# Sixth conv product, band matrices in thirds, contiguous norm writes and earlier-staged chunk states in a hybrid decoder layer on eight cores

## The chip, the cores and the metric

The kernel is one program that runs on all 8 cores of one Trainium2 chip, each core with its own share of the input. The metric is the device time of the slowest core in microseconds (us), lower is better. One core has five engines that run at the same time, each with its own instruction queue: TensorE (PE, its weight loads PEld), VectorE (DVE), ScalarE (ACT), GpSimd (POOL) and SyncE (SP, which here only issues transfers). They meet through semaphores, and transfers run on 16 DMA engines.

## The reference

One inference step of one decoder layer, on 4 new sequences of 2048 positions and 128 running sequences of 4 new tokens each, width 2048:

```python
def mixer(h, ...):
    proj = h @ w_in
    z, xbc, dt, cf_a, cf_g = jnp.split(proj, [s1, s2, s3, s4], axis=-1)
    xbc, ssd_buf = causal_dwconv(xbc, ssd_buf0, ssd_conv_w, ssd_conv_b)   # width 4
    xs, Bm, Cm = jnp.split(jax.nn.silu(xbc), ...)
    y, ssm = ssd_scan(xh, dt, A, Bm, Cm, ssm0)          # chunked recurrence, 32 heads
    y = y + d_skip[:, None] * xh
    y = rmsnorm(y.reshape(b, l, SSD_WIDTH) * jax.nn.silu(z), ssd_norm_w)
    u = cf_a * jax.nn.sigmoid(cf_g)
    u, cf_buf = causal_dwconv(u, cf_buf0, cf_conv_w, cf_conv_b)           # width 31
    u = jax.nn.silu(layernorm(u, cf_ln_w, cf_ln_b))
    return jnp.concatenate([y, u], axis=-1) @ w_out, ssm, ssd_buf, cf_buf

x = x + mixer(rmsnorm(x)); x = x + conv_ffn(rmsnorm(x)); y = rmsnorm(x)
```

The new states (recurrent state, last rows of each convolution) are outputs too.

## The kernel before

A core takes half of one new sequence (1024 positions and a halo) and 16 running sequences. Activations lie with features on the 128 partitions. A *strip* is 128 output features of a projection: 16 products per column tile, three tiles (t = 0, 1, 2) per strip, all in `gemm` (L491). Weights come in units of one strip through four buffers `wsl`, loaded by POOL (`loads`, L1596), as far ahead as the argument of `loads` allows and once the strip four units earlier has been multiplied.

**Stage 1** ends at about 447 us of the profile. It normalises the input, computes the prefix of the sequence up to the core's half, and the strips of x, B, C with their short convolution. Once per strip SP writes the last rows (`o_x`, L1771). Behind the 13th of these SP issues one DRAM-to-DRAM copy of the untouched rows of the old convolution state (`o_cf_old`, L1773). `dt_sums_m` multiplies the tables of the decays after the second main strip; its last product is `decq` (L552), which waits for VectorE's `rhs_q`.

**Stage 2** is one loop of 16 rounds s. Each round multiplies the gate strip and the value strip of the wide convolution (tiles `cg`, `ca`, six in all), and then convolves the strip of the round before (`conv`). The convolution of width 31 is done on TensorE: the product u is written to DRAM as [128 features x 8 phases] (`u_write`), read back with 16 features x 8 phases on the partitions (`u_read`, into `ush`), and multiplied by 5 band matrices per group g of 16 features, 40 matrices `band` in all, L710. VectorE builds `band` from the weights `wband` and a mask in one instruction (L1427). The 16 running sequences need their 30 old rows beside the new tokens: POOL loads the old rows (`hist_load`) and adds the new tokens to them (`new_tokens`, L1670), and the convolution waits for that sum. ScalarE adds the bias (`vph`, L1076 and L1077), SP writes the result to DRAM and reads it back as features (`v_write`, `v_read`, into `mixcf`).

Between the tiles lie the pieces of the scan, in an order written out by hand (`PIECES`). Every engine calls `point()` at the same places of the loop, six per round beside the gate and value tiles and four beside the convolution's groups, and does its own part of the next entry. One chunk of one head group takes four points: `p1` (transposes, segment sums, L629 to L639), `p2` (output from the state and state increment, L669 and L673), an empty one, and `p3` (output of the chunk, L648 and L651). The state `hst` of a head group is scaled by POOL (L1628) and increased by VectorE (L1399), and ScalarE casts it for the next chunk (L1045), all three in `p2`. Beside them run `ml` and `sm` for the running sequences' states: load (`h0_load`, L1780), cast (L1053), scaling on POOL (L1644), two products (L684, L688), addition (L1408), output (`o_sssm`, L1794). There are three buffers `h0f`; in `sm` SP issues the output of state n, then waits for it to have landed and loads state n + 3 into the same buffer.

**Stage 3** multiplies the 16 gate strips z. ScalarE squares the 16 convolved features (L1105), VectorE sums them, TensorE sums over partitions (`lns`, L744, at strip 1), VectorE makes mean and variance. At strips 7 to 14 two features each are normed: VectorE subtracts and multiplies into `lnt` (L1479, L1481), ScalarE applies scale, bias and silu and writes `mixcf` (`norm_cf`, L1112). There `lnt` is ordered by phase h and then by block m, and `mixcf` by block and then by phase, so:

```python
mixcf[:, q, 2:1026].rearrange("p (m h) -> p h m", h=PH)   # out, step 8 elements of bf16
v[:, :, 1:129]                                            # in, contiguous f32
```

After the two features comes the strip's gating: VectorE's product (L1485), ScalarE's square and weighting (L1120, L1121), POOL's running sum (L1699).

**Stage 4** is the output projection, which starts when the last feature is normed and its two weight units are there, and then the gated MLP, to the end; the change touches only the look-ahead of its first weights.

## Time and profile before

| | us |
|---|---|
| time of the kernel, median of 3 runs | 2575.35 (2573.96 to 2576.97) |
| the profiled execution's own time | 2567.73 |
| its span on the slowest core (core 1) | 2566.7 |
| the other cores' spans | 2544.6 to 2562.1 |
| TensorE busy in the span | 2271.5 (88%) |
| VectorE, ScalarE, GpSimd busy | 1259.0, 985.1, 599.1 |

The profile is one execution, on the slowest core. "Busy" is the time in which an engine had at least one instruction in work; TensorE's products overlap, so its count of products times their mean is more than its busy time. The granted clock (PEclk) is that of TensorE as a share of 2.4 GHz; where it is granted only half, 1.2 GHz, the same products take twice as long. Idle time ahead of an instruction is shown in brackets with what ended it.

### The profile page before, as it was taken

The numbers are of one execution on the slowest core, as the hardware profiler recorded it, in microseconds if no ns is written. First come the engines' busy times: TensorE is split into PE (matmuls) and PEld (weight loads), VectorE is DVE, ScalarE is ACT, GpSimd is POOL, SyncE is SP. The second block draws the span as 40 slices with busy tenths as digits, with TensorE's granted clock in tenths as the row PEclk, the third lists the DMA queues.
The fourth block names the chain that finished last, engine by engine and source line by source line (L and its number), as shares of the span: only waits on it lengthen the run. The fifth ranks groups of instructions, "written<-read, shape, count | busy, mean of one in ns | idle before, by whom it ended". The sixth has DMA issues, their size and how long they took to land.

```text
span 2566.7 us, 39581 instructions; the slowest of 8 cores (2544.6 to 2566.7 us)
## 1 busy us (share of the span) xinstructions
PE 2271.5 (88%) x14556; PEld 1410.7 (55%) x14556; DVE 1259.0 (49%) x1649; ACT 985.1 (38%) x1942; POOL 599.1 (23%) x766
## 2 busy tenths in 40 slices
PE   5899989788888887786569998999999999999995
PEld 3576556445454444453336665666666666666663
DVE  3687445566565555555533335544441134432456
ACT  3675545333334333357750001544430034420443
POOL 0000000554544545412122122101101110111223
PEclk9999999888898888798879999999999999999997
DMA  9553374477687886722125544544444444435813
GB/s 210 118 121 51 62 118 66 108 121 110 128 121 116 114 112 128 111 47 42 30 55 119 108 106 71 88 76 77 70 65 74 71 81 77 74 54 82 135 27 140
DMA packets 168604, 236.44 MB, mean 92 GB/s; under 512 B 76832, under 2 KB 113824, under 8 KB 168352
## 3 DMA queue, kind: packets, MB, share of 16 engines
q0 software_dynamic: 61136, 137.73, 36.0%
q1 hardware_dynamic: 107280, 96.20, 16.4%
q8 instruction: 119, 1.95, 0.3%
q14 instruction: 69, 0.57, 0.1%
HBM read 332.35 MB, written 42.64 MB: 146 GB/s over the span
## 4 chain that ended last, share of the span: by engine, by line
PE 70%; DVE 9%; DMA 7%; ACT 6%; issue 5%; POOL 3%; SPq 0%; DVEq 0%; ACTq 0%; POOLq 0%
PE pb L491 50%; PE pb L816 10%; DVE work L1427 3%; PE pb L710 3%; ACT arena L1112 3%; DMA o_sssm<-work 2%; PE pb L836 1%; DMA arena<-d_u 1%; DVE work L1479 1%; DMA o_x<-work 1%; DMA work<-st_ssm 1%; DVE arena L1565 1%; PE pb L651 1%; DVE work L1314 1%; POOL work L1748 1%
## 5 line engine op out<-in xcount | busy, mean ns | idle before, releaser
L491 PE MATMUL pb<-arena,wsl 128*128 128x360 bf16 (+6 forms) x10080 | 1623.6, 323 | 108.8 <-ACT work L1130 32.4
L491 PEld LDWEIGHTS pb<-arena,wsl 128*128 128x128 bf16 x10080 | 990.3, 99 | 724.8 <-issue 171.5
L1314 DVE SCALAR_TENSOR_TENSOR work<-work,prm_s 128x1120 f32<-128x1120 bf16 (+2 forms) x304 | 415.9, 1370 | 459.0 <-ACT work L1202 325.6
L816 PE MATMUL pb<-arena,wsl 128*128 128x360 bf16 (+1 forms) x1728 | 265.9, 317 | 0.5 <-DVE arena L1555 0.5
L1186 ACT CAST work<-pb 128x362 bf16<-128x362 f32 (+1 forms) x172 | 79.3, 465 | 418.6 <-PE pb L491 403.2
L816 PEld LDWEIGHTS pb<-arena,wsl 128*128 128x128 bf16 x1728 | 169.0, 98 | 97.1 <-issue 0.8
L1540 DVE TENSOR_TENSOR arena<-arena,pb 128x360 f32<-128x360 f32 (+2 forms) x144 | 75.2, 531 | 228.3 <-PE pb L816 202.6
L1596 POOL DMA_DIRECT2D wsl<-w_up x86 | 45.6, 530 | 481.3 <-PE pb L491 452.4
L710 PE MATMUL pb<-arena,work 128*128 128x209 bf16 x640 | 88.5, 303 | 72.2 <-POOL arena L1670 72.2
L1644 POOL TENSOR_TENSOR work<-work,arena 128x512 f32<-128x512 f32 x64 | 75.7, 1183 | 219.0 <-ACT work L1053 210.2
L710 PEld LDWEIGHTS pb<-arena,work 128*128 128x128 bf16 x640 | 68.9, 116 | 94.6 <-issue 88.1
L1202 ACT ACTIVATE work<-work,prm_s 128x1120 f32<-128x1120 bf16 x86 | 113.8, 1325 | 15.2 <-ACT work L1194 8.4
L1524 DVE TENSOR_TENSOR work<-pb,work 128x362 f32<-128x362 f32 (+2 forms) x48 | 25.7, 536 | 158.4 <-PE pb L491 135.7
L1596 POOL DMA_DIRECT2D wsl<-w_in x92 | 49.3, 540 | 226.8 <-PE pb L568 119.5
L1191 ACT CAST work<-pb 128x296 bf16<-128x296 f32 x86 | 35.1, 408 | 172.1 <-PE pb L491 163.8
L1427 DVE TENSOR_TENSOR work<-work,cmb 128x5120 bf16<-128x5120 bf16 x16 | 95.4, 5963 | 0.0
L1596 POOL DMA_DIRECT2D wsl<-w_down x64 | 33.8, 529 | 256.4 <-PE pb L816 198.0
L1162 ACT ACTIVATE work<-arena 128x1090 f32<-128x1090 f32 x15 | 16.7, 1113 | 194.2 <-DVE arena L1528 194.2
L1076 ACT ACTIVATE work<-pb,prm_s 128x129 bf16<-128x129 f32 x128 | 47.5, 371 | 113.4 <-PE pb L710 113.3
L1619 POOL TENSOR_TENSOR work<-dAl,cmb 114x912 bf16<-114x912 bf16 (+1 forms) x40 | 90.0, 2250 | 0.0
L1384 DVE SCALAR_TENSOR_TENSOR arena<-arena,prm_s,pb 128x114 bf16<-128x114 bf16 (+1 forms) x160 | 41.6, 322 | 89.7 <-PE pb L651 86.4
L1030 ACT ACTIVATE arena<-pb 114x456 f32<-114x456 f32 (+1 forms) x76 | 38.9, 553 | 114.6 <-PE pb L639 114.5
(219 smaller groups left out, 2325.2 us busy)
## 6 DMA issues: line engine op xcount, KB each, us to landing
wsl<-w_in POOLq DMA_DIRECT2D x92, 512.0 KB, 6.5
wsl<-w_up POOLq DMA_DIRECT2D x86, 512.0 KB, 5.3
work<-st_ssm SPq DMA_DIRECT2D x64, 256.0 KB, 4.1
o_sssm<-work SPq DMA_DIRECT2D x64, 256.0 KB, 4.6
wsl<-w_out POOLq DMA_DIRECT2D x32, 512.0 KB, 6.7
wsl<-w_down POOLq DMA_DIRECT2D x32, 352.0 KB, 5.0
arena<-xT SPq DMA_DIRECT2D x20, 448.0 KB, 8.2
arena<-xT SPq DMA_DIRECT2D x16, 545.0 KB, 5.0
```

Source lines behind the costliest of these rows:

```text
L491: x = pe.matmul(pb[bank][:, 0:n], lhsT=w[:, k, :], rhs=rhs(k), start=(first and k == 0), stop=(last and k == nk - 1))
L710: x = pe.matmul(pb[BANK[key]][:, o:o + MO], lhsT=band[:, 5 * g + d, :], rhs=ush[:, g, NSEQ + 3 - d:NSEQ + 3 - d + MO], start=(d == 0), sto ...
L816: x = pe.matmul(pb[b][:, 0:n], lhsT=w[:, k, :], rhs=gv[:, half * nb + k, a:a + n], start=(half == 0 and k == 0), stop=(half == 1 and k == ...
L1112: x = act.activation(out=out, in_=in_, func=AF.Silu, scale=pcf[:, q, 0:1], bias=pcf[:, q, 1:2])
L1186: act.copy(out=pre_f[pi][:, p0:p0 + n], in_=pb[b][:, 0:n]).then_inc(*act_wrote.post(("up", st, t)))
L1202: act.activation(out=acc_f[w_][:, 0:FLEN], in_=pre_f[n_ % 4][:, 2:FPRE], func=AF.Identity, scale=pffn[:, st, 2:3], bias=pffn[:, st, 3:4]). ...
L1314: x = dve.scalar_tensor_tensor(out=dst[:, 0:n], in0=src[:, i:i + n], scalar=w[:, i:i + 1], in1=dst[:, 0:n], op0=ALU.mult, op1=ALU.add)
L1427: dve.tensor_tensor(out=band.rearrange("p j (c h) -> p j c h", h=PH), in0=wband.rearrange("p (j h) -> p j h", h=PH).unsqueeze(2).to_broadc ...
L1540: dve.tensor_tensor(out=x1[:, o, a:a + n], in0=x1[:, o, a:a + n], in1=pb[BANK[("dn", hf, o, t)]][:, 0:n], op=ALU.add).then_inc(*dve_wrote. ...
L1596: pool.dma_start(out=wsl[i % NSLOT][:, 0:nk * 128], in_=src[s, :, k0 * 128:(k0 + nk) * 128]).then_inc(*w_landed[i % NSLOT].post(i))
L1619: x = pool.tensor_tensor(out=heads(Rb[part][0:rows, 0:8 * rows]), in0=d[0:rows, c, 8 * g:8 * g + 8].unsqueeze(2).to_broadcast([rows, 8, ro ...
L1644: pool.tensor_tensor(out=heads(h0f[n_ % NH0]), in0=heads(h0f[n_ % NH0]), in1=decq[:, c, 8 * g:8 * g + 8].unsqueeze(2).to_broadcast([128, 8 ...
```

## The change

- *New tokens by a sixth product.* In `conv`, each group of 16 features gets one more product of 16 columns with the same first band matrix, which adds the new tokens' share to the places of the running sequences. POOL's `new_tokens` is gone; the convolution waits for the old rows, the read-back and the band.
- *Band in thirds.* `build_band` makes 14, 13 and 13 of the 40 matrices, one part at each tile of the round, after the first of the tile's two points. `wband` has two buffers and is loaded one round further ahead, behind the six points of a round.
- *Norm written contiguously.* `norm_cf` orders its elements as `mixcf` does, and so reads `lnt` with a step of 145 f32 elements.
- *Chunk states a point apart.* POOL's scaling of `hst` moves from `p2` to `p1`, ScalarE's cast from `p2` to `p3`.
- *Old state copied later.* The copy of the old rows moves from stage 1 to the end of SP's part of stage 2.
- Also: the write of the convolved rows is issued by ScalarE in `conv` and no longer by SP; SP loads state n + 2 after the output of state n, for which it waits for the landing of output n - 1; the product `decq` and its exponential come after the third main strip; the partition sums of the mean are taken at strip 3 (VectorE's mean at strip 4); the look-ahead of the weight loads in stages 3 and 4 grows by two units.

```diff
--- before
+++ after
@@ -218 @@
-    n_e, n_a, n_d, n_c, n_b, n_f = 16480, NK * TM * 2, 8 * NW * 2, NK * NW * 2, NK * NV * 2, 12992
+    n_e, n_a, n_d, n_c, n_b, n_f = 16480, NK * TM * 2, 8 * NW * 2, NK * NW * 2, NK * NV * 2, 13120
     arena = sb("arena", [128, (n_e + n_a + n_d + n_c + n_b + n_f) // 2], BF16)
@@ -309 @@
     band = RW.take(40 * 128, BF16).rearrange("p (j c) -> p j c", j=40)
-    wband = RW.take(320, BF16)
+    wband = [RW.take(320, BF16), RF.take(320, BF16)]
     vph = RW.take(PH * MV, BF16).rearrange("p (g m) -> p g m", g=8)
@@ -547 @@
             pe.matmul(pb[7][:, 0:NCH * H], lhsT=ones_f[0:CH, :], rhs=dA, start=True, stop=True).then_inc(*mm_done.post("decC"))
+        def decay_q():
             E.wait_ge(dve_wrote, "rhs_q")
@@ -620 @@
             main_strip(s)
+            if s == ORDER[2]:
+                decay_q()
@@ -698 @@
         def conv(s):
-            E.wait_ge(dve_wrote, ("band", s))
+            E.wait_ge(dve_wrote, ("band", s, 2))
+            E.wait_ge(hist_in, s)
             E.wait_ge(ush_in, s)
-            E.wait_ge(pool_wrote, ("unew", s))
             for t in range(4):
@@ -708 @@
                         x = pe.matmul(pb[BANK[key]][:, o:o + MO], lhsT=band[:, 5 * g + d, :], rhs=ush[:, g, NSEQ + 3 - d:NSEQ + 3 - d + MO], start=(d == 0), stop=(d == 4))
+                        if d == 0:
+                            pe.matmul(seqs(pb[BANK[key]][:, o + 133:o + 213], 5)[:, :, 0], lhsT=band[:, 5 * g, :], rhs=ush[:, g, 0:NSEQ], start=False, stop=False)
                 x.then_inc(*mm_done.post(key))
@@ -736 @@
                 gemm(key, n, w, lambda k: hTm[:, k, c0:c0 + n], NK, *more)
-            if i == 1:
+            if i == 3:
                 for t, (c0, n) in enumerate(VT):
@@ -905 @@
                 act.activation(out=out[0:rows, 0:NCH, :].rearrange("p c h -> p (c h)"), in_=pb[bank][0:rows, 0:NCH * H], func=AF.Exp).then_inc(*act_wrote.post(name))
+        def decay_q():
             E.wait_ge(mm_done, "decq")
@@ -1019 @@
                 dt_exps()
+            if n_ == 3:
+                decay_q()
         silu_main(23)
@@ -1039 @@
                 item_1(g, c, CH)
-            elif what == "p2":
+            elif what == "p3":
                 if c < NCH - 1:
@@ -1076 @@
                 x.then_inc(*act_wrote.post(("cc", s, t)))
+                if t == 3:
+                    if s > 1:
+                        E.wait_ge(cf_in, s - 2)
+                    E.wait_ge(act_wrote, ("cc", s, 3))
+                    act.dma_start(out=d_v[s % 2].rearrange("(g q) m -> q g m", g=8), in_=vph).then_inc(*vph_out.post(s))
                 if s < NK - 1:
@@ -1107 @@
             v = lnt[q % 2].rearrange("p (h m) -> p h m", h=PH)
-            for out, in_ in ((mixcf[:, q, 0:2].unsqueeze(2), v[:, 6:8, 0:1]), (mixcf[:, q, 2:1026].rearrange("p (m h) -> p h m", h=PH), v[:, :, 1:129]),
-                             (mixcf[:, q, 1026:NW].rearrange("p (q h) -> p h q", h=4), v[:, 4:8, 129:MV])):
+            for out, in_ in ((mixcf[:, q, 0:2].unsqueeze(2), v[:, 6:8, 0:1]), (mixcf[:, q, 2:1026].rearrange("p (m h) -> p m h", h=PH), v[:, :, 1:129].rearrange("p h m -> p m h")),
+                             (mixcf[:, q, 1026:NW].rearrange("p (q h) -> p q h", h=4), v[:, 4:8, 129:MV].rearrange("p h q -> p q h"))):
                 x = act.activation(out=out, in_=in_, func=AF.Silu, scale=pcf[:, q, 0:1], bias=pcf[:, q, 1:2])
@@ -1420 @@
-        def build_band(s):
-            E.wait_ge(wband_in, s)
-            if s > 0:
-                E.wait_ge(mm_done, ("cc", s - 1, 3))
-            dve.tensor_tensor(out=band.rearrange("p j (c h) -> p j c h", h=PH), in0=wband.rearrange("p (j h) -> p j h", h=PH).unsqueeze(2).to_broadcast([128, 40, 16, PH]),
-                              in1=same_b.unsqueeze(1).unsqueeze(3).to_broadcast([128, 40, 16, PH]), op=ALU.mult).then_inc(*dve_wrote.post(("band", s)))
+        def build_band(s, part):
+            j0, j1 = (0, 14, 27, 40)[part:part + 2]
+            if part == 0:
+                E.wait_ge(wband_in[s % 2], s)
+                if s > 0:
+                    E.wait_ge(mm_done, ("cc", s - 1, 3))
+            dve.tensor_tensor(out=band[:, j0:j1, :].rearrange("p j (c h) -> p j c h", h=PH), in0=wband[s % 2].rearrange("p (j h) -> p j h", h=PH)[:, j0:j1, :].unsqueeze(2).to_broadcast([128, j1 - j0, 16, PH]),
+                              in1=same_b.unsqueeze(1).unsqueeze(3).to_broadcast([128, j1 - j0, 16, PH]), op=ALU.mult).then_inc(*dve_wrote.post(("band", s, part)))
...
         for s in range(NK):
-            if s > 0:
-                build_band(s - 1)
             for t, (c0, n) in enumerate(main_tiles(0)):
                 point()
+                if s > 0:
+                    build_band(s - 1, t)
                 n_ = 3 * s + t
@@ -1454 @@
                     point()
-        build_band(NK - 1)
+        for t in range(3):
+            build_band(NK - 1, t)
         for t in range(4):
@@ -1483 @@
             dve.tensor_tensor(out=yg[i % 2], in0=zs[i % 2], in1=xcx[:, i, :], op=ALU.mult).then_inc(*dve_wrote.post(("yg", i)))
-            if i == 2:
+            if i == 4:
                 for t, (c0, n) in enumerate(VT):
@@ -1621 @@
         def piece(what, g, c=None):
-            if what == "p2":
+            if what == "p1":
                 E.wait_ge(act_wrote, ("hstb", g, c))
...
                 pool.tensor_tensor(out=heads(hst[:, g, :]), in0=heads(hst[:, g, :]), in1=decC[:, c, 8 * g:8 * g + 8].unsqueeze(2).to_broadcast([128, 8, HP]), op=ALU.mult).then_inc(*pool_wrote.post(("hst", g, c)))
+            elif what == "p2":
                 E.wait_ge(mm_done, ("seg", g, c, 1))
@@ -1653 @@
         def band_load(s):
-            if s > 0:
-                E.wait_ge(dve_wrote, ("band", s - 1))
-            pool.dma_start(out=wband, in_=w_cf[s]).then_inc(*wband_in.post(s))
+            if s > 1:
+                E.wait_ge(dve_wrote, ("band", s - 2, 2))
+            pool.dma_start(out=wband[s % 2], in_=w_cf[s]).then_inc(*wband_in[s % 2].post(s))
...
-        def new_tokens(s):
-            E.wait_ge(hist_in, s)
-            E.wait_ge(ush_in, s)
-            at = ush[:, :, MU:MS].rearrange("p g (q w) -> p g q w", w=5)[:, :, :, 4]
-            pool.tensor_tensor(out=at, in0=at, in1=ush[:, :, 0:NSEQ], op=ALU.add).then_inc(*pool_wrote.post(("unew", s)))
         band_load(0)
+        band_load(1)
         for s in range(NK):
...
                 hist_load(s - 1)
-                band_load(s)
             loads(NPS + 24 + 2 * s + NSLOT)
...
                 point()
+            if 0 < s < NK - 1:
+                band_load(s + 1)
             if s > 0:
-                new_tokens(s - 1)
                 for t in range(4):
...
         hist_load(NK - 1)
-        new_tokens(NK - 1)
         for at in left:
...
         for i in range(NK):
-            loads(NPS + 56 + i + NSLOT)
+            loads(NPS + 56 + min(i + 2, NK) + NSLOT)
             E.wait_ge(act_wrote, ("sqz", i))
@@ -1700 @@
         for o in range(NK - 1):
-            loads(first + 2 * o + NSLOT)
+            loads(first + 2 * o + 2 + NSLOT)
             E.wait_ge(act_wrote, ("sq2", o))
@@ -1769 @@
             sp.dma_start(out=o_x[s], in_=stx[n_ % 2]).then_inc(*stx_out[n_ % 2].post(s))
-            if n_ == 12:
-                sp.dma_start(out=o_cf_old, in_=st_cf_old).then_inc(*old_out.post(0))
@@ -1792 @@
                 sp.dma_start(out=o_sssm[c, :, g * 512:(g + 1) * 512], in_=h0f[n_ % NH0]).then_inc(*h0_out[n_ % NH0].post(n_))
-                h0_load(n_ + NH0)
+                if n_ > 0:
+                    h0_load(n_ - 1 + NH0)
@@ -1814 @@
             sp.dma_start(out=ush[:, :, 0:MU], in_=d_u[s % 2].rearrange("(g q) m -> q g m", g=8)).then_inc(*ush_in.post(s))
-        def v_write(s):
-            if s > 1:
-                E.wait_ge(cf_in, s - 2)
-            E.wait_ge(act_wrote, ("cc", s, 3))
-            sp.dma_start(out=d_v[s % 2].rearrange("(g q) m -> q g m", g=8), in_=vph).then_inc(*vph_out.post(s))
@@ -1844 @@
                     point()
-                v_write(s - 1)
         u_read(NK - 1)
...
                 piece(*p)
-        v_write(NK - 1)
         v_read(NK - 1)
+        sp.dma_start(out=o_cf_old, in_=st_cf_old).then_inc(*old_out.post(0))
         for e in stage_end:
...
         for o in range(NK):
```

## Rows read from the trace of the kernel before

**Rows 1.** Busy time by stretch: PE, PEld, DVE, ACT, POOL, clock, DMA share, GB/s.
```profile
450.00:1080.00 630.00, 515.50 (x3177) 305.59 (x3177) 367.83 (x545) 230.94 (x621) 321.50 (x325) 0.87 0.73 117
...
1104.00:1155.00 51.00, 51.00 (x330) 32.11 (x329) 32.22 (x23) 32.15 (x40) 8.71 (x6) 1.00 0.25 44
...
1172.00:1314.00 142.00, 78.22 (x399) 41.92 (x397) 70.27 (x40) 109.22 (x89) 24.29 (x17) 0.80 0.18 30
```

**Rows 2.** Waits of TensorE, 384 to 1104 us: total us, times, longest.
```profile
PE pb L710 <- POOL arena L1670: 72.2, 16, 8.0
PE pb L684 <- ACT work L1053: 26.9, 8, 4.1
```

**Rows 3.** Busy time by stretch: the 15 rounds from band to band, and one.
```profile
475.14:1077.49 602.35, 494.12 (x3046) 292.82 (x3043) 353.26 (x522) 219.05 (x597) 305.69 (x297) 0.87 0.74 118
594.92:630.87 35.95, 31.36 (x221) 19.20 (x220) 24.06 (x37) 14.53 (x42) 15.83 (x29) 0.95 0.74 108
```

**Rows 4.** Chain that ended last, 860 to 950 us: start, us, what.
```profile
872.70 6.34 DVE work L1427
...
884.49 12.58 DMA o_sssm<-work
...
897.14 4.38 DMA work<-st_ssm
```

**Rows 5.** SP's own waits, 450 to 1104 us: total us, times, longest.
```profile
SPq L95 <- DMA o_sssm<-work: 281.2, 61, 12.2
```

**Rows 6.** TensorE in order of time: start, us, what, [idle before <-releaser].
```profile
238.23 0.61 PE L560 MATMUL pb<-cmb,work 128*128 128x128 bf16 x8
238.68 7.59 PE L491 MATMUL pb<-arena,wsl 128*128 128x365 bf16 x48
...
619.37 1.58 PE L710 MATMUL pb<-arena,work 128*128 128x209 bf16 x10 [4.31 <-POOL arena L1670]
...
626.63 1.08 PE L710 MATMUL pb<-arena,work 128*128 128x209 bf16 x10
627.54 0.39 PE L629 MATMUL pb<-cmb,arena 128*114 128x128 bf16 x4
```

**Rows 7.** End of stage 1, in order of time, and one transfer's landing.
```profile
382.70 0.84 ACT L954 CAST work<-pb 128x365 bf16<-128x365 f32 x2 [16.31 <-DMA o_x<-work]
...
383.31 16.97 PE L491 MATMUL pb<-arena,wsl 128*128 128x368 bf16 x95 [10.37 <-ACT work L954]
...
o_cf_old<-st_cf_old SPq DMA_DIRECT2D x1, 3328.0 KB, 28.9
```

**Rows 8.** TensorE in order of time, the decay product.
```profile
262.56 2.04 PE L552 MATMUL pb<-arena,ones_f 64*128 64x512 f32 x2 [4.20 <-DVE arena L1325]
```

**Rows 9.** Groups of instructions, 1104 to 1330 us: shapes, busy us, mean ns.
```profile
L1112 ACT ACTIVATE arena<-work,prm_s 128x1024 bf16<-128x1024 f32 x8 | 39.3, 4917 | 0.0
...
L1121 ACT ACTIVATE arena<-work,prm_s 128x1090 bf16<-128x1090 f32 x16 | 19.1, 1193 | 0.0
...
L1112 ACT ACTIVATE arena<-work,prm_s 128x64 bf16<-128x64 f32 x8 | 5.1, 638 | 0.0
```

**Rows 10.** Groups of VectorE's instructions, 450 to 1104 us.
```profile
L1445 DVE TENSOR_TENSOR arena<-pb,work 128x392 bf16<-128x392 f32 x16 | 13.6, 852 | 0.6 <-ACT arena L1037 0.6
...
L1450 DVE TENSOR_TENSOR arena<-pb,work 128x296 bf16<-128x296 f32 x16 | 10.9, 684 | 16.6 <-PE pb L491 16.5
```

**Rows 11.** One normed strip, in order of time.
```profile
1187.45 1.09 ACT L1120 ACTIVATE work<-work 128x1090 f32<-128x1090 f32 x1
...
1194.09 5.36 ACT L1112 ACTIVATE arena<-work,prm_s 128x2 bf16<-128x2 f32 x3 [4.10 <-DVE work L1481]
1195.37 1.37 DVE L1481 TENSOR_TENSOR arena<-arena 128x1160 f32<-128x1160 f32 x1
...
1205.20 1.09 ACT L1120 ACTIVATE work<-work 128x1090 f32<-128x1090 f32 x1
```

**Rows 12.** TensorE at the start of the output projection.
```profile
1321.16 15.01 PE L491 MATMUL pb<-arena,wsl 128*128 128x362 bf16 x80 [10.73 <-DMA wsl<-w_out]
```

More of the change, by code:

```diff
@@ L415, in build_program @@
     hist_in = Signal(nc, "hist_in", 16)
-    wband_in = Signal(nc, "wband_in", 16)
+    wband_in = [Signal(nc, "wband_in%d" % i, 16) for i in range(2)]
     uph_out = Signal(nc, "uph_out", 16)
@@ L432, in build_program @@
     stage_end = {e: Signal(nc, "stage_end_" + e) for e in ("act", "dve", "pool")}
-    signals = [mm_done, act_wrote, dve_wrote, pool_wrote, cm_in, prm_in, wdt_in, histx_in, histf_in, wlast_in, hist_in, wband_in, uph_out, ush_in, vph_out, cf_in, *w_landed, *x_in[0], *x_in[1], *x_in[2], *xr_in,
+    signals = [mm_done, act_wrote, dve_wrote, pool_wrote, cm_in, prm_in, wdt_in, histx_in, histf_in, wlast_in, hist_in, *wband_in, uph_out, ush_in, vph_out, cf_in, *w_landed, *x_in[0], *x_in[1], *x_in[2], *xr_in,
                *h0_in, *h0_out, *stx_out, stc_out, *stf_out, pssm_out, old_out, y_out, *stage_end.values()]
```

## The prediction, made before the change was built

> **What bounds the kernel now.** I read the profile from the coarse to the fine: busy time by stretch, then what TensorE waited for, then one round of the loop, then single waits. [rows 1] are stretches of the span. In the scan-and-convolution stage (450 to 1080 us) TensorE is busy 515.5 of 630 us at a mean granted clock of 0.87, so about 115 us are waits and a further part is work done at 1.2 instead of 2.4 GHz after them. In the norm stretch (1172 to 1314 us) it is busy 78 of 142 us while ScalarE is busy 109. Between the two (1104 to 1155) and in everything after the output projection has started TensorE is full, so only five places can give time: the end of the first stage, the decay product in it, the loop, the norm, and the start of the output projection.
>
> [rows 2] are the waits of TensorE in the loop. The convolution's first product (L710) waits 72.2 us in 16 waits for POOL's addition of the new tokens (L1670), a product of the sampled states (L684) 26.9 us for ScalarE's cast. [rows 3]: the 15 rounds from band build to band build take 602.35 us, 40.16 us each; the round from 594.92 is among the shortest, with 35.95 us. [rows 4] show what stands behind two of these waits. The band build holds VectorE for 6.34 us in one piece. An output of a sampled state takes 12.58 us to land, and because SP waits for that landing before it issues the next load, the load (4.38 us) and all that SP has behind it come late; ScalarE's cast, POOL's scaling and POOL's addition follow in order, and the convolution last. SP spends 281.2 us of the loop on such landings [rows 5].
>
> **The change, part by part.** *The loop.* The floor of one round comes from the round of 594.92. Its one long wait is the 4.31 us ahead of the convolution, and the ten products behind it take 1.58 us where an undisturbed group starts at 626.63 and hands over at 627.54, 0.91 us later [rows 6]. Some 4 us after the wait run at half rate, so about 2 us are lost to the clock. 35.95 - 4.31 - 2 = 29.6 us. The sixth product adds 8 of 16 columns to each round. No row has this shape. Below, it is bounded by nothing; above, by an ordinary product of the group, 0.091 us. The nearest row is eight 128-column transposes that start at 238.23 and hand over at 238.68, 0.056 us each [rows 6]: 8 x 0.056 = 0.45 us per round. Floor: about 30 us.
>
> What of the 10 us above the floor goes? The addition on POOL is gone, so the convolution no longer stands behind POOL's queue; it waits for the third of the band (built ahead of the last gate product on VectorE), the history and the read-back of the activations. The read-back is issued after SP's second point, and SP now waits for the landing of the previous output, not of the one just issued, so it comes well within the gate products of the round. The three band parts leave VectorE blocked for 6.34/3 = 2.1 us at a time. POOL's state scaling moves a point ahead and ScalarE's state cast a point back, which takes the cast out of the way of the sampled state's cast (the 26.9 us). The band's weights are loaded a round ahead, behind the points, so POOL's weight loads no longer wait for the band. The write of the convolved rows moves from SP to ScalarE's queue: 16 issues, each behind work that ScalarE itself has just done, with a wait for a read-back that is a round old; behind it stands only the next strip's tanh, and ScalarE is the least busy engine here [rows 1].
>
> Something stays. A state load now starts three points ahead of its use instead of five (less the landing). A point lasts 3 us at the floor, so the lead is some 9 us against 4.38 us for the load when it is undisturbed; when the output ahead of it needs 12.58 us the two are 17 us, as long as the five points from that output. VectorE is busy 353.26/15 = 23.6 us per round [rows 3], 79% of the floor, in order. I take a remainder of 2.5 us, a quarter of what is lost today, between 0 and about 6 (the wait for POOL replaced in most rounds by one for a load). Round: 32.5 us. Gain: 15 x (40.16 - 32.5) = **115 us**, with ends 150 and 60. The first round and the tail behind the last band have hardly any of these waits removed: 0.
>
> The Trainium skill ("Trainium Kernel Development and Optimization", Key Constraints) says that transfers issued from SP, ScalarE and POOL run on the same 16 DMA engines, and that spreading them saves only issue time. This speaks against the moved write: by it the move alone would give no landing time back, and I count none.
>
> *The end of the first stage.* The copy of the old state needs 28.9 us and four small outputs queue behind it; ScalarE waits 16.31 us for one, and TensorE 10.37 us for ScalarE [rows 7]. After that 95 products take 16.97 us, 0.179 each, against 7.59/48 = 0.158 at full rate [rows 6]: 2 us more. Gain **12.5 us**. The copy itself moves to the start of the gate stage, where DMA is busy a quarter of the time [rows 1] and four weight buffers hold 30 us of work, loaded earlier than now since the look-ahead grows by two. I cost it at nothing; without that cover, three loads 3 us late each would be 9 us.
>
> *The decay product* waits 4.20 us for VectorE [rows 8]; two strips later that input is long there. With the clock behind it and the product at full rate: **6 us** (4 to 7).
>
> *The norm.* Each of the 16 features has a 1024-element ACTIVATE of 4.92 us where 1090 contiguous elements take 1.19 us; its 64-element partner takes 0.64 us [rows 9]. Afterwards the write is contiguous and the read strides by 580 bytes. A strided read by ScalarE from SBUF is in no row. Bounds: 1.19 us if it costs nothing, 4.92 us if it costs as much as the strided write. The nearest row is VectorE's strided read, 0.852 us for 392 columns and 0.684 for 296, 1.75 ns per element with 0.17 us of start [rows 10]; for 1024 that makes 2.0 us. I take 2.0, nearest in kind, and 0.2 us less for the small one. One strip is two features: from one square to the next 1205.20 - 1187.45 = 17.75 us, the first of its ACTIVATEs starting 6.64 us into it [rows 11]; the other 11.1 us are two features with a gate tile each, 5.55 us apiece. With 2.0 us such a pair takes 5.55 - 2.92 - 0.2 = 2.4 us. VectorE then comes late: its second feature is ready 1195.37 + 1.37 - 1187.45 = 9.3 us into the strip (until now hidden). Strip: 9.4 + 2.4 = 11.8, say 11.9 us, above TensorE's 48 x 0.158 = 7.6 us. Eight strips: 8 x 5.85 = **47 us**; 54 at 1.19 us (strip 11.0), 0 at 4.92.
>
> The Trainium skill ("Advanced Engine Details and Errata", SBUF Cachelines) says that accesses which each hit another 16-byte line pay a penalty. The old write and the new read both do so; by it the gain could vanish, which is rival B below.
>
> The later mean (two strips) changes nothing: it is needed only in strip 5, and TensorE does the same products.
>
> *Output projection.* It waits 10.73 us for its first weights [rows 12]. Loading two units earlier, they land two strips ahead; the last normed feature is then the next late thing, a microsecond or so after TensorE is free. Gain **9 us** (8 to 12).
>
> **Sum.** 115 + 12.5 + 6 + 47 + 9 = 189.5 us. The profiled execution took 2567.73 us (span 2566.7), so 2378; the median of the runs shown is 2575.35, 7.6 us above it, so the forecast is **2386 us**.
>
> **Rivals.** *A, the loop finds another bound.* State loads come late (lead of three points, DMA already busy 0.74 of the loop [rows 3] with the same bytes in less time), or VectorE's in-order queue does. A round of 36 us gives 62 us instead of 115: 2439. For it: landings of 12.58 us; against: these are single ones, and weights are a round ahead. *B, the strided read costs what the strided write did.* No gain in the norm: 2433. Against: VectorE's strided read is much cheaper per element. *C, all goes well*: round 30.5, read at 1.19, weights 12: 2386 - 30 - 7 - 3 = 2346. *D, the other side, slower than before:* the read would have to cost far more than the write. The other gains of 142 us are eaten when a strip takes 17.75 + 142/8 = 35.5 us, that is with an ACTIVATE of some 13.8 us, 13 ns per element, three times the write. *E, the change does nothing to the order*: the convolution waits for its read-back as long as for POOL, and the round keeps 39 us: 2386 + 98 = 2484.
>
> **Chances.** Forecast (rounds of 31 to 34.5 us, read below 2.6 us) 0.50, A 0.22, B 0.10, C 0.10, D 0.03, E 0.05. Range 2340 to 2470: it takes in C, the forecast's own bounds (2355 to 2425), B and A's main part. A measurement of this kernel tells about 0.2% from no change: faster 0.96, same 0.01, slower 0.03.
>
> **What the profile after would show.** Right: TensorE's wait for L1670 gone and no wait above 2 us at most convolutions; rounds of 31 to 34 us with a granted clock above 0.92; band parts of about 2 us; the norm's 1024-element ACTIVATE at 2 us, strips of 12 us with VectorE the releaser of the second; no wait for the copy at the end of the first stage nor for the first output weights. Wrong: TensorE waiting for the sampled state's cast in most rounds with the load as its releaser (A), an ACTIVATE of 4 us or more (B, D), or the convolution's first product waiting for the read-back (E).

## The result and the profile after

| | before | after |
|---|---|---|
| median of four runs | 2574.65 us (2569.94 to 2576.97) | 2446.66 us (2437.46 to 2453.34) |
| profiled execution (span) | 2567.73 (2566.7) us | 2437.46 (2436.1) us |
| mean granted clock of the cores | 0.939 to 0.944 | 0.964 to 0.968 |

After is 0.9503 of before, 95% interval 0.9467 to 0.9538: 128 us less, where 189 were forecast. Some executions of any of these kernels take some per cent longer, with a lower granted clock on the cores of one die or both; the times and ratios below leave them out, and the one profile of such an execution, e6's, is read on the cores of the other die.

TensorE's list in order of time shows where each stretch begins (start, us; the releaser in brackets): the decay product, the gate stage (z), the sums of the output projection.

```profile
264.25 1.12 PE L554 MATMUL pb<-arena,ones_f 64*128 64x512 f32 x2
...
1021.01 29.71 PE L491 MATMUL pb<-arena,wsl 128*128 128x362 bf16 x192 [1.20 <-ACT work L1087]
...
1198.89 5.11 PE L491 MATMUL pb<-arena,wsl 128*128 128x362 bf16 x32 [1.49 <-ACT arena L1136]
1203.83 2.00 PE L763 MATMUL pb<-work,ones_f 128*128 128x362 f32 x6
```

POOL's first product of the loop:

```profile
431.33 1.70 POOL L1638 TENSOR_TENSOR work<-dAh,cmb 114x912 bf16<-114x912 bf16 x1
```

Before, that product started at 452.40, the gate stage at 1103.81 and the sums at 1336.01. So 21.1 us came ahead of the loop, 82.8 - 21.1 = 61.7 us in it, 132.2 - 82.8 = 49.4 us between the gate stage's start and the sums, and the rest of the span, 1230.7 us before and 1232.3 after, gave nothing (1.6 us more). That adds to the 130.6 us between the spans; the loop is where the forecast's 115 us shrank. These are the slowest cores of the two executions, core 1 before and core 0 after.

Busy time by stretch of the kernel after (us; PE, PEld, DVE, ACT, POOL, clock, DMA share, GB/s): the 15 rounds from first band part to first band part, the start of the gate stage, and the norm; they answer to [rows 1, 3].

```profile
456.63:996.71 540.08, 463.00 (x3156) 278.93 (x3153) 359.66 (x550) 213.69 (x592) 332.54 (x278) 0.93 0.83 131
...
1021.00:1072.00 51.00, 50.99 (x329) 32.11 (x330) 32.71 (x21) 33.56 (x42) 11.96 (x9) 1.00 0.75 131
1088.00:1190.00 102.00, 75.40 (x410) 42.88 (x408) 71.24 (x41) 69.24 (x89) 24.50 (x16) 0.87 0.27 44
```

A round takes 540.08/15 = 36.0 us; it was 40.16, and 32.5 was forecast. DMA was busy 0.74 of the loop and is busy 0.83, with the same transfers in less time. The copy of the old state now lies at the start of the gate stage, DMA 0.75 there instead of 0.25, and TensorE is full all the same.

What was waited for in the loop (427 to 1021 us: total us, times, longest), of TensorE and ScalarE and then of SP, answering to [rows 2, 5]:

```profile
ACT work L1063 <- DMA work<-st_ssm: 114.5, 25, 13.4
...
PE pb L688 <- ACT work L1063: 55.5, 16, 8.1
...
PE pb L714 <- DVE work L1445: 5.8, 4, 1.6
PE pb L714 <- DMA arena<-st_cf: 5.5, 1, 5.5
```

```profile
SPq L95 <- DVE work L1423: 247.2, 63, 16.0
...
SPq L95 <- DMA o_sssm<-work: 55.3, 20, 7.9
```

L1063 is ScalarE's cast of a sampled state, L688 the product that reads it, L714 the convolution. The convolution's wait for POOL is gone; the product of the sampled states waits twice as long as before (26.9 us), and ScalarE waits 114.5 us for the loads of these states where it waited 12.3. SP's waits for the landings of these states' outputs fell from 281.2 to 55.3 us. The chain that ended last (start, us, what) is threaded with the loads, 28.9% of it in the loop, which [rows 4] had with 4.38 us:

```profile
488.24 0.69 DVE work L1423
489.43 18.41 DMA work<-st_ssm
507.97 0.63 ACT work L1063
508.74 0.60 PE pb L688
...
594.72 0.69 DVE work L1423
595.90 17.21 DMA work<-st_ssm
613.19 0.63 ACT work L1063
```

In six places the same chain goes through the landing of an output, 7.9 to 13.2 us, that SP awaits before it issues a load: the wait of the kernel before is shorter, not gone. SP's own list around the second load (start, us that the issue itself took) shows the read-back `arena<-d_u` issued right behind it, and the next output's issue held up for 6.40 us, where the median issue takes 0.34:

```profile
595.90 0.85 SPq L1791 DMA_DIRECT2D work<-st_ssm  x1
596.91 1.92 SPq L1828 DMA_DIRECT2D arena<-d_u  x1
602.86 6.40 SPq L1805 DMA_DIRECT2D o_sssm<-work  x1
```

The norm by groups (shapes, xcount, busy us, mean ns), answering to [rows 9], and one strip, answering to [rows 11]:

```profile
L1127 ACT ACTIVATE arena<-work,prm_s 128x1024 bf16<-128x1024 f32 x8 | 17.1, 2140 | 0.0
...
L1127 ACT ACTIVATE arena<-work,prm_s 128x64 bf16<-128x64 f32 x8 | 3.8, 481 | 0.0
```

```profile
1112.32 1.09 ACT L1135 ACTIVATE work<-work 128x1090 f32<-128x1090 f32 x1
...
1112.51 1.30 DVE L1504 TENSOR_TENSOR work<-work,arena 128x1090 f32<-128x1090 f32 x1 [3.62 <-ACT work L1145]
...
1113.63 2.54 POOL L1712 TENSOR_TENSOR work<-work 128x1090 f32<-128x1090 f32 x1 [9.67 <-ACT work L1135]
...
1113.72 3.67 DVE L1498 TENSOR_TENSOR work<-arena 128x1160 f32<-128x1160 bf16 x1
...
1118.78 1.36 DVE L1498 TENSOR_TENSOR arena<-arena 128x1160 f32<-128x1160 bf16 x1
...
1118.96 2.80 ACT L1127 ACTIVATE arena<-work,prm_s 128x2 bf16<-128x2 f32 x3 [4.10 <-DVE work L1500]
...
1122.02 2.76 ACT L1127 ACTIVATE arena<-arena,prm_s 128x2 bf16<-128x2 f32 x3
...
1125.04 1.10 ACT L1135 ACTIVATE work<-work 128x1090 f32<-128x1090 f32 x1
```

The strip takes 1125.04 - 1112.32 = 12.7 us instead of 17.75.

### The profile page after: what moved, and what is told of

Read it like the earlier page. It is cut to its first block, busy times and chain, and to the rows that moved or that the text cites. A ratio compares the mean times of both kernels' runs of the same rounds, so it can differ in the third digit from the quotient of the medians.

```text
span 2436.1 us, 39932 instructions; the slowest of 8 cores (2420.1 to 2436.1 us)
## 1 busy us (share of the span) xinstructions
PE 2230.5 (92%) x14684; PEld 1395.4 (57%) x14684; DVE 1274.1 (52%) x1681; ACT 942.6 (39%) x1944; POOL 626.7 (26%) x750
## 4 chain that ended last, share of the span: by engine, by line
PE 71%; DMA 13%; DVE 6%; ACT 4%; POOL 3%; issue 2%; SPq 0%; ACTq 0%; DVEq 0%; POOLq 0%
PE pb L491 53%; PE pb L822 11%; DMA work<-st_ssm 7%; DMA o_sssm<-work 3%; ACT arena L1127 2%; PE pb L714 2%; PE pb L842 1%; DMA arena<-xT 1%; DVE work L1498 1%; POOL work L1638 1%; DMA arena<-d_u 1%; POOL work L1761 1%; DVE arena L1584 1%; DMA arena<-st_cf 1%; POOL work L1664 1%
## 5 line engine op out<-in xcount | busy, mean ns | idle before, releaser
L491 PE MATMUL pb<-arena,wsl 128*128 128x360 bf16 (+6 forms) x10080 | 1615.8, 322 | 53.4 <-ACT work L1145 15.2
L1638 POOL TENSOR_TENSOR work<-dAl,cmb 114x912 bf16<-114x912 bf16 (+1 forms) x40 | 106.3, 2659 | 0.0
L1063 ACT CAST work<-work 128x512 bf16<-128x512 f32 x64 | 39.9, 624 | 122.9 <-DMA work<-st_ssm 114.5
L714 PE MATMUL pb<-arena,work 128*128 128x209 bf16 x640 | 72.6, 258 | 14.9 <-DVE work L1445 5.8
L1399 DVE SCALAR_TENSOR_TENSOR arena<-arena,prm_s,pb 128x114 bf16<-128x114 bf16 (+1 forms) x160 | 41.7, 323 | 71.0 <-PE pb L655 71.0
L688 PE MATMUL pb<-work 128*64 128x512 bf16 x64 | 27.1, 424 | 55.5 <-ACT work L1063 55.5
L1269 DVE SCALAR_TENSOR_TENSOR arena<-arena,prm_s 128x224 bf16<-128x224 f32 (+2 forms) x176 | 59.4, 416 | 34.6 <-ACT arena L895 34.6
L1423 DVE TENSOR_TENSOR work<-work,pb 128x512 f32<-128x512 f32 x64 | 43.7, 683 | 63.7 <-PE pb L692 47.9
```

Source lines behind the costliest of these rows:

```text
L491: x = pe.matmul(pb[bank][:, 0:n], lhsT=w[:, k, :], rhs=rhs(k), start=(first and k == 0), stop=(last and k == nk - 1))
L714: x = pe.matmul(pb[BANK[key]][:, o:o + MO], lhsT=band[:, 5 * g + d, :], rhs=ush[:, g, NSEQ + 3 - d:NSEQ + 3 - d + MO], start=(d == 0), sto ...
L1269: x = dve.scalar_tensor_tensor(out=dst[:, k, a:a + n], in0=xst[j % NXS][:, k, 0:n], scalar=pn[:, k, 0:1], in1=rst0[j % 2][:, 0:n], op0=ALU ...
L1638: x = pool.tensor_tensor(out=heads(Rb[part][0:rows, 0:8 * rows]), in0=d[0:rows, c, 8 * g:8 * g + 8].unsqueeze(2).to_broadcast([rows, 8, ro ...
```

## Experiments

Theory 1: the loop is held by the lead of the state loads. With three buffers, and SP no longer waiting for the output it has just issued, a load starts three points ahead of its use instead of five. Its rivals: the DMA engines are so full that a load lands late whenever it is asked for (2), or VectorE's in-order queue takes the place of POOL's (3). All ratios are of the kernel before on the same chip; the changed kernel has 0.9503, and 0.9483 in a second measurement (e5), and differences to it below go by 0.949, the mean of the two, unless e5 is named. Three chips served: one for e1 to e4, one for e5 to e8, one for e9 to e12. One per cent is 26 us. The round is the mean from band to band in the profiled execution; the last columns are TensorE's waits in the loop, us in total on the slowest core.

| kernel | ratio (95%) | round, us | cast of the sampled state | read-back | other |
|---|---|---|---|---|---|
| before | 1 | 40.2 | 26.9 | | POOL 72.2 |
| changed | 0.9503 (0.9467, 0.9538) | 36.0 | 55.5 | 3.4 | |
| e5 changed again | 0.9483 (0.9451, 0.9516) | 36.0 | 52.6 | 4.1 | |
| e1 old load order | 0.9498 (0.9472, 0.9523) | 35.4 | 29.9 | 20.2 | |
| e2 four buffers | 0.9311 (0.9286, 0.9337) | 32.4 | 2.7 | 13.5 | |
| e4 new tokens by POOL | 0.9768 (0.9742, 0.9794) | 40.7 | 55.7 | | POOL 57.7 |
| e7 chunk points back | 0.9518 (0.9484, 0.9552) | 37.1 | 69.4 | 3.2 | |
| e9 sixth product alone | 0.9867 (0.9835, 0.9898) | 37.5 | 32.8 | 33.5 | |
| e10 band whole | 0.9498 (0.9478, 0.9517) | 35.8 | 0 | 0 | VectorE 40.4 |
| e8 four buffers, early subtract | 0.9280 (0.9255, 0.9305) | 34.4 | 0 | 46.5 | |
| e11 and reads earlier | 0.9194 (0.9178, 0.9210) | 31.7 | 0.5 | 4.0 | |
| e12 and five buffers | 0.9197 (0.9179, 0.9214) | 31.7 | 0 | 4.4 | |

**e5, the changed kernel again,** without an edit, as a reference on the chip of e6 to e8.

> The changed kernel itself once more, on the chip of the other experiments, so that they have a reference there. Expected: its ratio of before, 0.950, and a loop of 35 to 36 us a round.

Both came so: 0.9483 and rounds of 36.0 us.

**e1, the old load order.**

```diff
-                if n_ > 0:
-                    h0_load(n_ - 1 + NH0)
+                h0_load(n_ + NH0)
```

> The changed kernel with one thing put back: SP, having issued the output of a sampled state, waits for that output's landing and issues the load into the same buffer at once (five points ahead of its use), instead of the load of the buffer freed one output earlier (three points ahead). Theory 1, the shorter lead is what holds the loop at 37 us a round: TensorE's wait for the sampled state's cast (55.5 us in the changed kernel's loop) falls under 25 us and the kernel gets faster, by 15 to 40 us. Rival, the swap was a gain and loads are late for other reasons: SP waits 200 us and more for landings of outputs again, the reads of the convolution's input that stand behind them come late, TensorE's waits in the loop grow and the kernel is 10 to 40 us slower.

The time is that of the changed kernel, which neither expectation had. Each came half true: the wait for the cast fell to 29.9 us, not under 25, and SP waited 373.5 us for landings, so that the reads behind it came late and the convolution waited 20.2 us for them. The swap of the load alone exchanges one delay for the other.

**e2, four buffers.**

```diff
-NH0 = 3
+NH0 = 4
...
-    h0f = [RW.take(512) for _ in range(NH0)]
+    h0f = [RW.take(512) for _ in range(3)] + [mixcf[:, 15 - i, 0:1024].bitcast(F32) for i in range(NH0 - 3)]
...
+            if NH0 - 3 > NK - 1 - s:
+                i = 3 + NK - 1 - s
+                E.wait_ge(h0_out[i], max(n for n in range(len(H0S)) if n % NH0 == i))
```

> The changed kernel with a fourth buffer for sampled states, laid in a row of the feature buffer that is written only at the end of the loop (its write then waits for the last output). Loads start five points ahead again, and SP still does not wait for the output just issued. Theory 1, the lead: TensorE's wait for the cast of the sampled state falls from 55.5 us to under 15, ScalarE's wait for the load from 150 us to under 40, the loop loses about 2.5 us a round and the kernel takes about 2410 us (35 us less). Theory 2, the DMA engines are full (0.80 of the loop) and every load lands late however early it is asked for: the waits stay above 40 us, the time moves by less than 8 us. Theory 3, VectorE's in-order queue is the bound: the wait for the load goes but another one, for VectorE, takes its place; less than 10 us gained.

Theory 1 holds. The waits of the loop in this kernel (total us, times, longest):

```profile
PE pb L714 <- DMA arena<-d_u: 13.5, 8, 4.0
...
PE pb L688 <- ACT work L1063: 2.7, 1, 2.7
...
ACT work L1063 <- DMA work<-st_ssm: 15.1, 5, 5.3
...
ACT work L1063 <- DMA arena<-st_ssm: 6.1, 4, 3.8
```

The wait for the cast went from 55.5 to 2.7 us, a round from 36.0 to 32.4 us, and the kernel from 0.949 to 0.931 of before, some 46 us. The DMA share of the loop rose to 0.89 at the same time (the row below), so 0.83 had not been the limit, which speaks against theory 2; no wait for VectorE grew to take the place, which speaks against 3. The loads land no sooner than in the changed kernel (median 6.6 us against 4.8, the longest 15.5 against 19.2); they are issued earlier.

```profile
454.45:940.40 485.95, 448.66 (x3156) 276.72 (x3153) 368.52 (x550) 213.25 (x592) 319.53 (x278) 0.96 0.89 145
```

**e3, the strided write.** The norm's two reads and writes as they were.

```diff
-(mixcf[:, q, 2:1026].rearrange("p (m h) -> p m h", h=PH), v[:, :, 1:129].rearrange("p h m -> p m h")),
+(mixcf[:, q, 2:1026].rearrange("p (m h) -> p h m", h=PH), v[:, :, 1:129]),
```

> The changed kernel with the norm's write strided and its read contiguous again, all else as changed. If the whole gain of the norm stretch is that instruction: ACTIVATE of 1024 elements back at 4.9 us from 2.1, strips at 17 to 18 us from 12.7, kernel 35 to 45 us slower (about 2487). If other edits of that stretch (the later mean, earlier weights) made a part of it: strips of 15 to 16 us and under 30 us slower.

Measured 0.9625 (0.9600, 0.9650), some 34 us slower than the changed kernel; ACTIVATE back at 4.9 us, the strip at 1107.26 - 1089.51 = 17.75 us:

```profile
1089.51 1.09 ACT L1135 ACTIVATE work<-work 128x1090 f32<-128x1090 f32 x1
...
1096.14 5.37 ACT L1127 ACTIVATE arena<-work,prm_s 128x2 bf16<-128x2 f32 x3 [4.10 <-DVE work L1500]
...
1101.72 5.34 ACT L1127 ACTIVATE arena<-arena,prm_s 128x2 bf16<-128x2 f32 x3
...
1107.26 1.09 ACT L1135 ACTIVATE work<-work 128x1090 f32<-128x1090 f32 x1
```

Eight strips are 8 x 5.0 = 40 us in the trace; the 34 us have an uncertainty of some 11. The whole gain of the strips is that one instruction; the later mean has no part in it.

**e4, the new tokens by POOL.**

```diff
+            E.wait_ge(pool_wrote, ("unew", s))
...
-                        if d == 0:
-                            pe.matmul(seqs(pb[BANK[key]][:, o + 133:o + 213], 5)[:, :, 0], ...)
...
+                new_tokens(s - 1)
...
```

> The changed kernel with the sixth product left out and POOL adding the new tokens again ahead of each convolution; all else as changed. If the convolution's wait for POOL was a cost of its own: TensorE waits 40 to 70 us for that addition again and the kernel is 25 to 60 us slower. Rival, that wait only stood in for the late read-back of the activations and for the other late transfers (the read-back now takes 15.2 us from issue, 7.0 before): the kernel is within 8 us of the changed one, and the waits for the cast of the sampled state shrink by what the wait for POOL takes.

The wait for POOL was a cost of its own: 57.7 us of it are back, the waits for the cast are as long as in the changed kernel, and the two add up.

```profile
PE pb L715 <- POOL arena L1689: 57.7, 15, 5.1
PE pb L688 <- ACT work L1062: 55.7, 12, 6.0
```

The clock between the bands falls from 0.93 to 0.86, a round takes 40.7 us, as in the kernel before, and the kernel is some 70 us slower than the changed one, more than the 25 to 60 expected. Without the sixth product everything else that was done to the loop gives nothing in it.

**e9, the sixth product alone,** in the kernel before.

```diff
-            E.wait_ge(pool_wrote, ("unew", s))
...
+                        if d == 0:
+                            pe.matmul(seqs(pb[BANK[key]][:, o + 133:o + 213], 5)[:, :, 0], ...)
...
-                new_tokens(s - 1)
...
```

> The kernel before with one part of the change alone: the sixth product in place of POOL's addition of the new tokens. If the wait for POOL (72.2 us in the loop of the kernel before) was a cost of its own: it goes, the clock behind it comes back, and this kernel is 60 to 90 us faster than before, that is most of the 128 us that the whole change gave. Rival, the convolution then waits for other late work (the band built in one piece of 6.3 us, the read-back behind SP's waits for landings): under 35 us faster.

It is 34 us faster (26 to 42), far from the 60 to 90 of the first expectation and at the edge of the rival's "under 35". The wait for POOL went, and the waits behind it came forward:

```profile
PE pb L710 <- DMA arena<-d_u: 33.5, 13, 5.6
PE pb L684 <- ACT work L1055: 32.8, 13, 3.8
```

Removed from the changed kernel the product costs 70 us, alone it gives 34: what it is worth depends on how early SP's reads and loads are, and the gains of the parts are no terms of a sum.

**e7, the chunk state's points.**

```diff
-            if what == "p1":
+            if what == "p2":
                 E.wait_ge(act_wrote, ("hstb", g, c))
...
-            elif what == "p3":
+            elif what == "p2":
                 if c < NCH - 1:
```

> The changed kernel with POOL's scaling of the chunk state and ScalarE's cast of it back at the point where they were. If the move took the cast out of the way of the sampled state's cast, as the forecast said: TensorE's wait for the sampled cast grows from 55 to 75 us or more and the kernel is 10 to 30 us slower. Rival, the sampled cast waits for its load alone, whatever stands ahead of it: within 6 us.

The wait for the cast grew from e5's 52.6 to 69.4 us, short of the 75 expected, and a round by 1.1 us, 17 us in the profiles; but the profiled execution of e7 was 12 us above its median. ScalarE now waits 71.0 us in 32 waits for VectorE's addition (L1414) ahead of the chunk state's cast, a wait that e5 doesn't have. Of the time, 9 us slower than e5, the intervals leave open anything from some 3 us faster to 21 us slower. The trace speaks for the first expectation; the time can't settle it.

**e10, the band in one stretch.**

```diff
-                if s > 0:
-                    build_band(s - 1, t)
+                if s > 0 and t == 0:
+                    for part in range(3):
+                        build_band(s - 1, part)
```

> The changed kernel with the three parts of the band built one behind the other ahead of the first gate product, as one stretch of some 6.5 us on VectorE. If that stretch was one of the loop's costs: TensorE and ScalarE wait for VectorE's work behind it, rounds a microsecond or more longer, 10 to 30 us slower. Rival, VectorE has the slack in that place (busy two thirds of the loop) and the convolution no longer waits for the last third (9.5 us in six waits): within 8 us, or a few us faster.

The time is the same, but not for the rival's reason. TensorE now waits for VectorE's work behind the band instead, and the sampled states are so late anyway that their loads are in time: its waits (first three rows) and ScalarE's.

```profile
PE pb L642 <- DVE work L1423: 40.4, 15, 4.7
...
PE pb L677 <- ACT work L1042: 20.3, 11, 3.8
...
PE pb L652 <- DVE work L1393: 10.4, 6, 2.5
...
ACT work L1063 <- DMA work<-st_ssm: 21.6, 13, 3.6
```

Either delay alone holds the round at 36 us. What the thirds are worth where the loads come early wasn't tried.

**e6, the copy in the first stage.**

```diff
+            if n_ == 12:
+                sp.dma_start(out=o_cf_old, in_=st_cf_old).then_inc(*old_out.post(0))
...
-        sp.dma_start(out=o_cf_old, in_=st_cf_old).then_inc(*old_out.post(0))
```

> The changed kernel with the copy of the old state put back into the first stage. By the forecast's term: ScalarE waits 16 us for a small output at the end of the stage, TensorE 10 us for ScalarE, the loop starts 12 to 13 us later and the kernel is 12 us slower. Rival, the copy costs the same wherever it lies, since the gate stage then gives back what it now pays: within 3 us.

Measured 0.9517 (0.9481, 0.9552), 9 us slower than e5, with an interval of the difference from about 4 us faster to 21 slower: not settled by the time. The waits at the end of the stage are back in full; on core 0 (total us, times, longest)

```profile
ACT work L962 <- DMA o_x<-work: 16.2, 1, 16.2
...
PE pb L491 <- ACT work L962: 10.3, 1, 10.3
```

and the loop starts there at 445.01 us, in e5's core 0 at 430.91: 14.1 us later. On the other cores of this die it starts 7.8, 13.9 and 9.8 us later, 11.4 on the mean of the four. That the gate stage pays something for the copy isn't in the trace: TensorE is full over it.

**e8, the early subtraction,** with four buffers: VectorE centres and scales the next strip's first feature ahead of this strip's gate product.

```diff
-                for q in (2 * (i - 7), 2 * (i - 7) + 1):
+                for q in [0, 1, 2] if i == 7 else [q for q in (2 * (i - 7) + 1, 2 * (i - 7) + 2) if q < NK]:
```

> The kernel with four state buffers, and in the norm VectorE centres and scales the first feature of the next strip before this strip's gate product instead of behind it. If a strip of 12.7 us is a ring of VectorE and ScalarE in turn (ScalarE waits 4.1 us for VectorE, VectorE 3.6 us for ScalarE): strips of 9 to 10 us and 18 to 25 us less than with four buffers alone. Rival, VectorE's subtraction beside POOL's sum (3.67 us instead of 1.36) only moves to another place: strips of 11 us or more, under 12 us less.

The strip is as expected, ScalarE's wait 1.0 instead of 4.1 us:

```profile
1093.24 2.82 ACT L1127 ACTIVATE arena<-arena,prm_s 128x2 bf16<-128x2 f32 x3 [1.04 <-DVE arena L1500]
...
1096.32 1.10 ACT L1135 ACTIVATE work<-work 128x1090 f32<-128x1090 f32 x1
```

The next square is at 1106.04: strips of 9.7 us. The kernel gained 8 us over e2 instead of the 18 to 25 expected (by the intervals from 1 us lost to 17 gained), since the loop, which is the same code as in e2, took 34.4 us a round here. On its slowest core the convolution waited 46.5 us for its read-back, on the other cores 17.5 to 41.7; in e2 that wait was 2.1 to 18.1. With the loads in time, this read is the next thing on the edge. Why it was later here isn't shown: e2 and e8 ran on different chips.

**e11, reads earlier.**

```diff
         for s in range(NK):
-            point()
-            point()
             if s > 0:
                 u_read(s - 1)
-            point()
-            point()
-            if s > 1:
-                v_read(s - 2)
-            point()
-            point()
+            for t in range(6):
+                point()
...
             u_write(s)
+            if s > 1:
+                v_read(s - 2)
```

> Four state buffers, the early subtraction, and SP's read-back of the convolution's input issued ahead of the round's first point instead of behind its second, that of the convolved rows at the round's end instead of behind its fourth. Expected if the waits of 46.5 us for the read-back in the run with the early subtraction are a matter of when it is issued: they fall under 10 us, rounds come to 32 us or less in every run, and the kernel stands at 0.915 to 0.925 of before. Rival, the read-back is late because the DMA engines are full whenever it is issued: the same time as with the early subtraction (0.928), with the waits moved to the state loads that now stand behind it.

The first expectation holds: 0.9194, a median of 2351.76 us against 2557.71 before. That is 30 us less than e2 (0.0117 of before), from the strips and from rounds of 31.7 us; the read-back is waited for 4.0 us in all. The spans of the cores lie within 7.2 us of each other in the profiled execution and within 11 to 15 in the four others that count, in e8 within 37.2 and 21 to 38.

```profile
455.54:930.90 475.36, 441.73 (x3156) 273.20 (x3153) 363.94 (x549) 212.80 (x592) 323.18 (x278) 0.98 0.94 149
```

In the loop DMA is busy 0.94 of the time at 149 GB/s, where the changed kernel had 0.83 and 131: full DMA engines were not what held that kernel. TensorE is busy 441.73 of 475.36 us, 0.93, at a clock of 0.98; which of the two limits this loop next wasn't tried.

**e12, five buffers,** against e11.

```diff
-NH0 = 4
+NH0 = 5
```

> As the kernel with earlier reads, with a fifth state buffer (loads eight points ahead). If lead is still short: ScalarE's waits for state loads fall further and the loop loses another 5 us or more. If four buffers were enough: the same within 5 us.

The same time: four were enough.

## Where the prediction held and where it failed, step by step

The time is 61 us above the forecast's 2386, and the loop alone is 53 us of it. What happened is rival A, with its figure (a round of 36 us) and its mechanism (state loads late at a lead of three points); the case held to be likeliest was not it. The time lies inside the stated range, 2340 to 2470, because that range was drawn to take in most of A, at a chance of 0.22.

*The loop.* The step that failed is "I take a remainder of 2.5 us". It measured 36.0 - 30 = 6 us, the upper end named there. The text had set a lead of 9 us against a load of 4.38 us "when it is undisturbed", and had seen the 17 us of a landing and a load. The median load of the loop does land in 4.8 us; the loads on the chain take 10 to 19 us (18.41 and 17.21 above). The longest of them have the read-back of the convolution's input, 296 KB, issued right behind them, and weights of 512 KB and outputs are under way too; which of these makes them long isn't shown. So the lead should have been set against the long landings, and the row of 12.58 us in [rows 4], an output of the same size, was the one to use. e2 shows that the lead was the cause: with five points back, the wait for the cast is 2.7 us and a round takes 32.4 us. That this is nearly the forecast's 32.5 is luck, since the remainder of 2.5 us was a quarter of the loss and not worked out. The rest of the step held: TensorE's wait for L1670 is gone, the convolution waits longer than 2 us only twice (5.5 us for the history, 2.3 for the read-back), the clock is 0.93, and the shortest rounds are 30.7 us, and 30.3 in e2 (its last one aside), against a floor of 30. The sixth product is cheaper than costed: TensorE starts a group of twelve at 907.54 and hands over at 908.49 us, 0.95 us against 0.91 for ten, that is 0.02 each or 0.16 us a round instead of 0.45. Of the parts taken back one at a time it matters most (e4), though alone it gives half (e9). The band's parts take 2.0 to 2.3 us on average, as said, but for the first part in every second round, 3.6; they bring nothing in this kernel (e10), which the forecast, with one remainder for all parts of the loop, did not tell apart. Moving the chunk state's cast was to take away the 26.9 us of waits for the sampled state's cast; these waits doubled, though without the move they are longer still (e7).

*The copy* was forecast at 12.5 us. The loop starts 21.1 us earlier, of which 8.4 are there well behind the decay product and ahead of the copy (ScalarE's cast of the same strip starts at 344.01 us before and at 335.59 after), so 12.7 are the copy's; e6 shows 7.8 to 14.1 by core. It is free in the gate stage, as costed.

*The decay product*: 6 us forecast, 6.9 measured (8.4 less the 1.5 us that the kernel before was behind already ahead of it), the product itself 1.12 us at full rate with no wait ahead of it.

*The norm*: 47 us forecast, 40 measured. The strided read costs 2.1 us where 2.0 were worked out from VectorE's strided read, and rival B is out; that a row of another engine with another step came so near is luck as far as these runs show. The strip is 12.7 instead of 11.9 us: the three ACTIVATEs of a feature went from 5.36 us [rows 11] to 2.80, 2.56 less, where the step took 2.92 + 0.2 off. So ScalarE itself, and not VectorE, sets the start of the second feature, 9.7 us into the strip where 9.3 was forecast.

By the Trainium skill ("Advanced Engine Details and Errata", SBUF Cachelines) accesses that each hit another 16-byte line pay a penalty. The trace agrees: both strided forms cost more than the contiguous one (1.19 us for 1090 elements). Its size differs here between the two, 2.1 us for the read and 4.9 us for the write.

*Output projection*: 9 us forecast; the wait of 10.73 us became 2.47 and 1.49 us, and 49.4 - 40 = 9 us came.

*The moved write* was costed at nothing. Its landing has a median of 9.7 us on ScalarE's queue; on SP's it had 11.7. SP still waits for it before the read of the convolved rows, 43.9 us in the loop after and 49.7 before. By the Trainium skill ("Trainium Kernel Development and Optimization", Key Constraints) the queues share the engines, and issuing from several saves only issue time. Whether the 2 us come from the move no run here shows, as the move alone wasn't tried.

*Rival E* didn't occur in the changed kernel (3.4 us of waits for the read-back, though its median landing rose from 7.0 to 15.2 us), but stood right behind: the read-back is what the convolution waits for in e9 and in e8.

## What to carry to other kernels

When a wait is removed, as here, by issuing a load later instead of waiting longer, set the new lead against the longest landings of that stretch, not the median, and count points, not microseconds: the points shrink with the gain. One more buffer was worth 46 us here, while the two orders of issue with three buffers came to the same time. Gains of parts that remove waits of the same round do not add; look for the wait that stands next behind each.

## What the runs showed of the hardware

For 1024 elements ScalarE took 2.1 us with a strided read (f32, step 580 bytes) and 4.9 us with a strided write (bf16, step 16 bytes). VectorE's subtraction of two operands in SBUF (L1498) takes 1.36 us in the second feature of a strip, and 3.67 us where it starts 0.09 us after POOL's sum of 2.54 us: it ends at 1117.39 us, and POOL's end at 1116.17 with 1.36 us more is 1117.53. By the Trainium skill ("SBUF — State Buffer", SBUF: two separate sides) a VectorE instruction with two SBUF inputs and a POOL instruction that reads SBUF take a common port for a whole instruction, and the later one is blocked until the first is through. The trace agrees with that within 0.14 us.

One and the same loop code took 32.4 us a round in one execution and 34.4 in another, on another chip (e2 and e8), while the read-back was on the edge, and the cores of e8 lay 21 to 38 us apart; with the reads earlier (e11) they lay 7 to 15 us apart.
